# Feed-forward of a diffusion trunk on eight cores: spread convolution taps, an unsplit context down-product, and a token-major end

## The edit

The taps of the next tile's convolution stand between the other operations of VectorE's list, and the down-weight subtraction is made one tile earlier. The down-weights are kept in seven buffers, unsplit. The context part of the down-product is made from them without a split, for four tiles at a time, each on its own 32 columns of TensorE, and the four parts are added by one matmul with a constant. Before the first up-product, TensorE spreads the gate over tokens and turns `h` to token-major; ScalarE copies both out. The latent end then runs on rows of tokens: gate, residual, sum of squares, root, scale and two row stores; the context has a store of its own. In the SSD scan one clearing of semaphores moves from between its two halves to behind them. Of the removed code, what the functions above show is mostly left out here.

```diff
-STORED = {"m": 16 * 2, "ssd": 16 * 3, "ml": 16 * 4, "y": 16 * (4 + KD)}
+STORED = {"m": 16 * 2, "ssd": 16 * 3, "ml": 16 * 4, "y": 16 * (4 + 3)}
...
@@ -1214,6 +1214,7 @@
...
+        opened = len(OPEN)
...
-        opened = len(OPEN)
         ssd_states(nc, a, k, g, scr, o, x, b, snap, sf, f, early)
+        ssd_forward(nc, a, k, g, scr, x, b, snap, sf, f, branch, ml)
         clear_sems(nc, opened)
-        ssd_forward(nc, a, k, g, scr, x, b, snap, sf, f, branch, ml)
...
-        NU, WR, DR, YR, LAG, READY = 2 * FT, UP_RING, 3, 3, 1, UP_RING - 1
-        PER_BANK = 3
+        NU, WR, DR, SR, YR, LAG, READY = 2 * FT, UP_RING, 7, 3, 3, 1, UP_RING - 1
+        STRIPS = 4
...
         u = ctx.enter_context(nc.sbuf_tensor("u2", [P, KD, 2, M], F32R))
...
-        F_LO = slice(OWN_L, 2 * OWN_L), slice(2 * OWN_L + SEL, 2 * OWN)
-        F_FROM = slice(0, OWN_L), slice(OWN_L, OWN)
+        dh = ctx.enter_context(nc.sbuf_tensor("wh_d", [P, SR, D], F32R))
...
+        fx = ctx.enter_context(nc.sbuf_tensor("fx", [P, YR, 2, OWN_L], F32R))
+        fc = ctx.enter_context(nc.sbuf_tensor("fc", [P, 2 * STRIPS, GROUP], F32))
...
+        h_tok = ctx.enter_context(nc.sbuf_tensor("h_tok", [P, 2, 512], F32))
+        g_tok = ctx.enter_context(nc.sbuf_tensor("g_tok", [P, 2, 512], F32))
+        n_tok = ctx.enter_context(nc.sbuf_tensor("n_tok", [P, 2, 512], F32))
...
         dacc = ctx.enter_context(nc.psum_tensor("dacc", [P, 2, 512], F32))
-        cacc = ctx.enter_context(nc.psum_tensor("cacc", [2 * SEL, 2, 512], F32))
...
+        cacc = ctx.enter_context(nc.psum_tensor("cacc", [P, 2, 512], F32))
+
+        c_tok, square = dr[:, 1, :], dr[:, 2, :]
+        c_sum, ss = uacc[:, 0, 0:KD * SEL].rearrange("p (i n) -> p i n", i=KD), uacc[:, 1, 0:SEL]
...
+        def group(q):
+            return range(STRIPS * q, min(STRIPS * q + STRIPS, FT))
+
+        GROUPS = -(-FT // STRIPS)
+        DOWN_AT = {min(2 * f + 4, NU - 1) if f >= 3 else 2 * f + 1: [] for f in range(FT)}
+        for f in range(FT):
+            DOWN_AT[min(2 * f + 4, NU - 1) if f >= 3 else 2 * f + 1].append(f)
...
-                if i % 2 == 1:
-                    f = i // 2
+                for f in DOWN_AT.get(i, ()):
                     if f >= DR:
                         sp.wait_ge(d_lo, f - DR + 1)
+                        sp.wait_ge(ctx_done, (f - DR) // STRIPS + 1)
                     sp.dma_start(dr[:, f % DR, :], a["w_down"][f]).then_inc(d_in[f % DR], 16)
-            for i in range(KD):
-                sp.wait_ge(y_ready, i + 1)
-                sp.dma_start(o["y"][:, i, :], h[:, i, OWN0:M]).then_inc(o["stored"], 16)
+            sp.dma_start(n_tok[:, :, :], a["final_norm"].rearrange("p (b n) -> p b n", b=2)).then_inc(norm_in, 16)
+            for b, ready in enumerate((y_ready, t_scale)):
+                sp.wait_ge(ready, 1)
+                sp.dma_start(o["y"][:, b * 512:(b + 1) * 512], n_tok[:, b, :]).then_inc(o["stored"], 16)
+            sp.wait_ge(c_y, 1)
+            sp.dma_start(o["yc"], hc[:, :, :]).then_inc(o["stored"], 16)
...
+                if f == 0:
+                    pe.wait_ge(held, 2)
                 g_, first, last = f % YR, f == 0, f == FT - 1
-                both = slice(F_HI[1].start, F_LO[1].stop)
-
-                for x, w, dst, start, stop in ((F_HI[0], dh, dacc, first, False), (F_HI[0], dl, dacc, False, False),
-                                               (F_LO[0], dh, dacc, False, last), (both, dh, cacc, first, False),
-                                               (F_HI[1], dl, cacc[0:SEL], False, last)):
-                    for n in range(2):
-                        m = pe.matmul(dst[:, n, :], fx[:, g_, x], w[:, f % DR, n * 512:(n + 1) * 512], start=start,
-                                      stop=stop, skip_group_check=True)
-                m.then_inc(down_done, 1)
-
+                for n in range(2):
+                    cols = slice(n * 512, (n + 1) * 512)
+                    for x, w, start, stop in ((0, dh, first, False), (1, dh, False, False), (0, dl, False, last)):
+                        m = pe.matmul(dacc[:, n, :], fx[:, g_, x, :], w[:, f % SR, cols], start=start, stop=stop)
+                    if last:
+                        m.then_inc(half_done, 1)
+                if not last:
+                    m.then_inc(down_done, 1)
+
+            def down_context(q):
+                pe.wait_ge(f_hi, group(q)[-1] + 1)
+                if q == 0:
+                    pe.wait_ge(held, 4)
+                for n in range(2):
+                    for f in group(q):
+                        s = f % STRIPS
+                        m = pe.matmul(cacc[GROUP * s:GROUP * (s + 1), n, :], fc[:, f % (2 * STRIPS), :],
+                                      dr[:, f % DR, n * 512:(n + 1) * 512], start=(q == 0), stop=(f + STRIPS >= FT),
+                                      skip_group_check=True)
+                m.then_inc(ctx_done, 1)
+
+            for i in range(KD):
+                pe.matmul(dacc[:, i // 4, (i % 4) * P:(i % 4 + 1) * P], spread(k["mod"][:, 40 + i, 1:2], [P, P]),
+                          const(k, "ident"), start=True, stop=True, skip_group_check=True).then_inc(turned, 1)
+            for i in range(KD):
+                pe.transpose(cacc[:, i // 4, (i % 4) * P:(i % 4 + 1) * P], h[:, i, OWN0:OWN0 + OWN_L],
+                             const(k, "ident")).then_inc(turned, 1)
 
             pe.wait_ge(w_hi, READY)
             pe.wait_ge(w_lo, READY)
...
-            for f in range(FT - LAG, FT):
-                down(f)
-
+                    if (f - LAG) % STRIPS == STRIPS - 1:
+                        down_context((f - LAG) // STRIPS)
+            down_context(GROUPS - 1)
+            down(FT - 1)
+
+            pe.wait_ge(c_out, 2)
             for i in range(KD):
...
+                m = pe.matmul(c_sum[:, i, :], c_tok[:, i * P:(i + 1) * P], const(k, "strips", n=SEL), start=(i == 0),
+                              stop=True, skip_group_check=True)
+            m.then_inc(c_summed, 1)
+            pe.wait_ge(c_square, 1)
+            pe.matmul(ss, const(k, "ones"), sumc[:, :], start=True, stop=True).then_inc(c_ss, 1)
 
...
+                if f >= SR:
+                    act.wait_ge(down_done, f - SR + 1)
+                act.activation(dh[:, f % SR, :], dr[:, f % DR, :], ACT.Copy).then_inc(d_hi, 1)
...
+                act.activation(dst[:, 1:1 + OWN_R, 1:1 + GRID_W], rows[:, 2:2 + OWN_R, :], ACT.Copy)
+                act.activation(dst[:, 1 + OWN_R, 1:1 + SEL], src[:, CONTEXT], ACT.Copy)
                 for n, r in enumerate((0, GR - 1)):
-                    act.activation(dst[:, r, 1:1 + GRID_W], rows[:, n, :], ACT.Copy,
-                                   scale=place[:, FC["rows"] + n:FC["rows"] + n + 1])
-                act.activation(dst[:, 1:1 + OWN_R, 1:1 + GRID_W], rows[:, 2:2 + OWN_R, :], ACT.Copy)
-                act.activation(dst[:, 1 + OWN_R, 1:1 + SEL], src[:, CONTEXT], ACT.Copy).then_inc(g_evac, 1)
+                    m = act.activation(dst[:, r, 1:1 + GRID_W], rows[:, n, :], ACT.Copy,
+                                       scale=place[:, FC["rows"] + n:FC["rows"] + n + 1])
+                m.then_inc(g_evac, 1)
...
-                for dst, t in zip(F_HI, F_FROM):
-                    m = act.activation(fx[:, f % YR, dst], own(y[:, f % YR, :, :])[:, t], ACT.Copy)
-                m.then_inc(f_hi, 1)
+                if f >= 2 * STRIPS:
+                    act.wait_ge(ctx_done, f // STRIPS - 1)
+                yf = own(y[:, f % YR, :, :])
+                act.activation(fc[:, f % (2 * STRIPS), 0:SEL], yf[:, OWN_L:OWN], ACT.Copy)
+                act.activation(fx[:, f % YR, 0, :], yf[:, 0:OWN_L], ACT.Copy).then_inc(f_hi, 1)
...
+
+            act.wait_ge(turned, 2 * KD)
+            for n, (dst, src) in enumerate(((g_tok, dacc), (h_tok, cacc))):
+                for b in range(2):
+                    act.activation(dst[:, b, :], src[:, b, :], ACT.Copy).then_inc(held, 1)
             for f in range(FT):
                 if f and 2 * f + READY + 1 < NU:
                     high(2 * f + READY + 1)
-                silu(f)
                 if f:
                     high_down(f)
                 if f + 1 < FT:
                     evac(f + 1)
+                silu(f)
                 first_half(f)
                 if 2 * f + READY + 2 < NU:
                     high(2 * f + READY + 2)
                 act_high(f)
 
...
+            act.activation(spare[:, :], const(k, "eps"), ACT.Sqrt)
+            act.wait_ge(ctx_done, GROUPS)
+            act.activation(c_tok[:, 0:512], cacc[:, 0, :], ACT.Copy).then_inc(c_out, 1)
+            for b in range(2):
+                act.wait_ge(t_ready, b + 1)
+                act.activation(square[:, b * 512:(b + 1) * 512], h_tok[:, b, :], ACT.Square,
+                               accum_out=sums[:, b:b + 1]).then_inc(t_square, 1)
+            act.wait_ge(s_added, 1)
```

(194 more changed lines are left out.)

15 lines of the change are left out of this document (removed).

## The program it belongs to

```python
def conv_ffn(u, lp, on_grid):
    g, val = _split(u @ lp['w_up'], (D_FF, D_FF))     # D_FF = 2816
    if on_grid:   # latent tokens: depthwise 3x3 on rows of 64
        ...
        g = dwconv2d(...)
    else:         # context tokens: width 3
        g = dwconv1d(g, lp['ffn_conv_w'][1], lp['ffn_conv_b'])
    return (jax.nn.silu(g) * val) @ lp['w_down']

# trunk_layer, after the mixer
u = rmsnorm(h, lp['norm_ffn']) * (1.0 + scale2) + shift2
h = h + gate2 * conv_ffn(u, lp, on_grid)
# and after the layer
y = rmsnorm(h, final_norm)
```

## Where the time went without the edit

| | |
|---|---|
| time, median of 3 (lowest, highest) | 1059.43 us (1059.35, 1059.81) |
| span of the profiled execution, slowest core | 1057.1 us |
| spans of the eight cores | 1043.4 to 1057.1 us |
| 920 to 960 us: TensorE, VectorE, ScalarE, GpSimd busy | 39.94, 36.97, 24.77, 5.53 of 40 us |
| granted clock in that stretch | 1.00 |
| granted clock 1030 to 1040, 1040 to 1057 us | 0.83, 0.66 |

### Its profile

One profiled execution on the slowest core, in us unless ns is written; L12 is line 12 of the kernel. 1 busy time (PEld: TensorE's weight loads), 2 busy tenths in 40 slices (PEclk: granted clock), 3 DMA queues, 4 the chain that ended last, 5 costly groups with the idle time before them and its releaser, 6 DMA issues. The chain is left out here.

```text
span 1057.1 us, 14972 instructions; the slowest of 8 cores (1043.4 to 1057.1 us)
## 1 busy us (share of the span) xinstructions
PE 931.5 (88%) x5763; PEld 809.0 (77%) x5763; DVE 550.6 (52%) x931; ACT 420.0 (40%) x846; POOL 202.2 (19%) x231
## 2 busy tenths in 40 slices
PE   4699999989999999999696888598498878999996
PEld 1378999969989999888564667487398776888884
DVE  2434366753023434010035974255758569999984
ACT  4353322231146544120023213344554456565652
POOL 0300000000001111101053722231335301111110
PEclk9699999989999999999887888588699889999997
DMA  8732444454454776223165206320254335666620
GB/s 264 246 120 89 161 164 161 138 195 158 164 204 155 227 221 212 88 69 100 40 188 181 83 1 172 119 89 1 91 194 154 127 139 180 215 202 208 213 80 23
DMA packets 63830, 154.24 MB, mean 146 GB/s; under 512 B 6096, under 2 KB 30688, under 8 KB 63072
## 3 DMA queue, kind: packets, MB, share of 16 engines
q1 hardware_dynamic: 58064, 132.39, 39.5%
q0 software_dynamic: 5696, 20.91, 5.0%
HBM read 132.97 MB, written 20.30 MB: 145 GB/s over the span
## 5 line engine op out<-in xcount | busy, mean ns | idle before, releaser
L992 DVE TENSOR_TENSOR wl<-raw,wh 128x1024 fp32r<-128x1024 f32 x58 | 70.9, 1225 | 187.8 <-ACT wh L876 187.5
L269 PE MATMUL acc<-uh,wh 128*128 128x274 f32 (+3 forms) x616 | 164.3, 321 | 1.3 <-issue 1.3
L269 PE MATMUL acc<-uh,wl 128*128 128x274 f32 (+3 forms) x616 | 162.4, 318 | 0.0
L269 PE MATMUL acc<-ul,wh 128*128 128x274 f32 (+3 forms) x616 | 162.3, 318 | 0.0
L269 PEld LDWEIGHTS acc<-uh,wh 128*128 128x128 f32 x616 | 114.5, 191 | 15.8 <-issue 15.6
L269 PEld LDWEIGHTS acc<-ul,wh 128*128 128x128 f32 x616 | 115.4, 190 | 0.0
L269 PEld LDWEIGHTS acc<-uh,wl 128*128 128x128 f32 x616 | 115.2, 190 | 0.0
L876 ACT ACTIVATE wh<-raw 128x1024 fp32r<-128x1024 f32 x58 | 61.3, 1059 | 104.9 <-DMA raw<-in_w_in_ch 96.7
L2580 PE MATMUL acc_o<-a_hi,wh_o 128*128 128x274 f32 x192 | 59.6, 311 | 13.1 <-DVE a_lo L2606 11.0
L2959 DVE SCALAR_TENSOR_TENSOR y<-gp,par,y 128x128 f32<-128x128 f32 (+1 forms) x176 | 64.8, 368 | 7.4 <-ACT gp L2871 1.9
L2776 PE MATMUL uacc<-u,wh_u 128*128 128x274 f32 x176 | 52.7, 299 | 6.1 <-DVE u L2947 5.1
(11 more groups left out here) (417 smaller groups left out, 1991.5 us busy)
## 6 DMA issues: line engine op xcount, KB each, us to landing
raw<-in_w_in_ch SPq DMA_DIRECT2D x53, 512.0 KB, 5.5
raw_u<-in_w_up SPq DMA_DIRECT2D x44, 512.0 KB, 5.0
raw<-in_w_ada SPq DMA_DIRECT2D x38, 512.0 KB, 6.6
raw<-in_w_o SPq DMA_DIRECT2D x24, 512.0 KB, 4.4
raw_d<-in_w_down SPq DMA_DIRECT2D x22, 512.0 KB, 4.3
scr_xbc<-branch POOLq DMA_DIRECT2D x10, 576.0 KB, 9.0
raw<-scr_xbc SPq DMA_DIRECT2D x9, 640.0 KB, 6.2
wa<-in_w_ada SPq DMA_DIRECT2D x10, 512.0 KB, 10.9
```

Source lines behind the costliest of these rows:

```text
L269: ins = pe.matmul(acc[:, bank, 0:n], w, act[:, kt, t0:t0 + n], start=(kt == 0 and s), stop=(last_k and e))
L992: dve.tensor_tensor(lo, w, hi.bitcast(F32), ALU.subtract).then_inc(lo_done, 1)
```

## Timing with the edit

Run time went down by 2.6%.

The changed kernel is faster: against the kernel before the ratio is 0.9738, with a 95% interval of 0.968 to 0.9797. The median of its six executions is 1040.77 us, where six of the kernel before have 1059.99 us; single executions go from 1029.34 to 1113.5 us, since in three of them one die ran at a lower clock and took longer; the ratio leaves those out, and the other three took 1029.34 to 1035.39 us. By the ratio the change brings 27.8 us (1059.99 x 0.0262; 21.5 to 33.9 us by the interval). The profiled execution took 1034.57 us.

The account below looks back on a forecast made before the run. The prediction took VectorE and TensorE to share the limit of a 7.58 us tile, with TensorE setting about 6.95 us after the change. Its sum was 1059.4 - 13 (tiles) - 11 (end) - 1 (last down-products) + 3 (start) = 1037 us, range 1030 to 1047 us.

Parts of the forecast that it names:

- VectorE's list, forecast 6.8 us per tile: Feed-forward tile on VectorE: from 7.58 us to about 6.8 us, with subtractions between the taps hiding most latencies.
- 0.6 us of latencies off: Between VectorE's taps: independent instructions start some 0.1 us earlier than dependent ones, so about 0.6 us per tile goes.
- 0.2 us of stall: VectorE's tile: a stall of some 0.2 us waiting for ScalarE's down-weight copy, set against the latency gain.
- TensorE's list, forecast 6.95 us per tile: Feed-forward tile on TensorE: after the context product's change, TensorE sets the tile at about 6.95 us.
- 0.92 us of split matmuls: TensorE's tile: four split context matmuls, 0.46 us for each two, leave the list.
- 0.54 us of strips: TensorE's tile: two unsplit context matmuls come in on four overlapping strips, 0.27 us net each.
- 0.15 us more for weight loads and waits: TensorE's tile: some 0.15 us of weight loads and waits goes along with the context product's gain of about 0.4 us.
- the strongest counter-case: Strips do not overlap: TensorE about 0.7 us longer per tile, start costs 6 us, kernel near 1068 us; slower 0.04.
- the tiles at 13 us: Feed-forward tiles: about 13 us gained over 20 tiles, with TensorE setting about 6.95 us each.
- the start at 3 us: Start of the feed-forward: sixteen small matmuls and four copies cost about 3 us.
- The end, forecast 11 us and 1 us: After the last matmuls: token-major path of about 9 us saves 11 us; the two last down-products save 1 us.
- The moved clearing of semaphores, forecast nothing: SSD scan: moving the semaphore clear was counted as costing and gaining nothing.

## Review

### Why the prediction was right, with sizes that were off

**The main cause.** The kernel gains 26.8 us in the feed-forward, 200.8 to 174.0 us on the profiled cores: about 16 us in the 21 tile periods (156.6 to 140.6 us) and about 12 us behind the last SiLU (27.2 to 15.2 us), less 1.2 us at the start. In the steady tiles of the kernel before, VectorE set 7.58 us, and TensorE's list was close behind it. With the context product split again and the rest changed, TensorE was busy all the time and a tile took 7.32 us; with the taps put back into one block and the rest changed, 7.59 us; with both undone, 7.58 us; in the changed kernel, 6.96 us. So the new order of VectorE's and ScalarE's lists alone is worth about 6 us in 21 periods, the unsplit context product alone nothing, both together 15.5 us: once VectorE's list is shorter than 7.32 us, TensorE's has to fall too. Which part of the new order gives how much is not shown: taps, down-weight subtraction and ScalarE's order were put back together.

**Direction and range.** 1037 us was forecast with 1030 to 1047 us; the median is 1040.77 us, and by the ratio to the kernel before the gain is 27.8 us where 22.4 us were forecast. The feed-forward accounts for 26.8 us of that: the tiles gave 3.0 us more than forecast and the start cost 1.8 us less, and the end gave what was forecast.

**VectorE's list, forecast 6.8 us per tile.** It is 6.75 us (944.04 to 950.79), but the forecast's terms do not add up to it: 0.6 us of latencies off and 0.2 us of stall on make 7.18 us out of 7.58 us, and 6.88 us if the old wait of 0.30 us for the up-weight copy goes as well. Measured, 0.62 us of latency went between the taps, 0.33 us with the three subtractions and the two value operations, and the wait of 0.30 us; a stall of 0.42 us came in, as two taps and the wait behind them hold 1.07 us (947.60 to 948.67), where two such taps alone hold 0.39 and 0.26 us. The forecast had the taps' latency right, had half of the stall and did not count the other two. A tap of 128x128 whose follower needs its result holds 0.39 us of the queue and otherwise 0.26 us; one of 128x192 holds 0.45 and 0.33 us (in the kernel before, taps of one block start at 870.09, 870.54, 870.99 and 871.38). Of the stall, the down-weight subtraction at 948.67 starts as ScalarE's copy ends at 948.64, as forecast. The Trainium skill, "VectorE: DVE Perf Modes", section "The DRAIN you can't avoid", says that a semaphore after each of eight copies cost nothing extra; here a tap that waits on the one before costs about 0.1 us more than one that doesn't, and this measurement decides.

**TensorE's list, forecast 6.95 us per tile.** In the steady part four tiles take 27.82 us, 6.96 us each. That this was met to 0.01 us is luck. The forecast took TensorE's need before as the whole 7.58 us, took 0.92 us of split matmuls away, put 0.54 us of strips in and took 0.15 us more for weight loads and waits, which no row shows; that makes 7.05 us, not 6.95 us. The runs show a need of 7.32 us with the split product, so 0.26 us of the 7.58 us was slack and the unsplit product took 0.36 us off. The price of the strips was right: a group of four tiles lengthens TensorE's round by 2.07 us (8.51 less 6.44 us), 0.52 us per tile. With the four tiles on one strip the group took 7.05 us instead of 1.92 us and a steady tile 8.24 us, so the strongest counter-case, strips that do not overlap, did not happen. Its price was right in the steady tile, 0.7 us above the kernel before, where one strip gave 0.66 us. Its sum was not: it made the whole kernel some 9 us longer than before, and on one strip the feed-forward took 201.1 to 201.4 us, against 200.8 us before. The lead of TensorE in the first tiles took about half of the difference, and a start that cost 1.2 and not 6 us the other half.

**What failed: the tiles at 13 us.** They gave 16.0 us. The forecast took 7.58 less 6.95 us for 20 tiles. The first periods run at VectorE's 6.75 us while TensorE spends its lead, and the 20 periods fell from 150.0 to 135.8 us, 14.2 us. The last period fell from 6.6 to 4.8 us, which the forecast left out: in the new order VectorE's last up-weight subtraction, 1.2 us, is made ahead of it, and it waits 0.29 us instead of 0.61 us for ScalarE's copy of the down-weight.

**What failed: the start at 3 us.** It cost 1.2 us (17.0 to 18.2 us from VectorE's first instruction to the first SiLU), and only a part of it for what the forecast named, sixteen small matmuls and four copies. With these kept and the taps put back into one block, the start took 17.3 to 17.4 us, some 0.3 us more than before; the other 0.9 us came with the new order of VectorE's and ScalarE's lists, in which ScalarE copies the second tile's gate and loads its table (875.71 to 876.99) directly ahead of the first SiLU at 877.00. The sixteen matmuls moved the first up-product by 1.45 us only, from 2.35 to 3.80 us after VectorE's first instruction, since TensorE had waited there for VectorE. It then ran less of its way at the lower clock: with TensorE at work from 858.62 us on, matmuls of 274 columns started 0.23 us apart until about 864.5 us before; with TensorE at work from 858.77 us on, until 863.6 us in the changed kernel; and 0.13 us apart from there (granted clock from 850 to 870 us: 0.83 and 0.91). ScalarE's first copy of a gate began 12.1 us after VectorE's first instruction, not later than the 12.8 us before.

**The end, forecast 11 us and 1 us.** From the last down-matmul on 10.2 us went (19.8 to 9.6 us), and 1.8 us before it. Some of the 1.8 us is TensorE's clock: from 1031 to 1035 us it was 0.60 in the kernel before, and pairs of 512-column matmuls of the down-product started 0.85 us apart, where at 1.00 in the changed kernel they start 0.46 us apart. With both tile changes undone the tail was 16.9 to 17.1 us, so the end's gain is its own and was rightly counted beside the tiles. The path behind the last matmul was forecast at about 9 us and took 9.6 us; VectorE was held up there by GpSimd, as told below.

**The moved clearing of semaphores, forecast nothing.** From the last matmul of the first scan half to the first of the second pass 6.2 to 6.7 us before and 5.2 to 6.7 us after; from the end of the second half to the next branch 6.0 to 6.9 us before and 6.7 to 7.6 us after. Medians over the eight cores are 6.55 and 6.3 us, and 6.9 and 7.55 us, so it costs about 0.4 us. That was read from the two traces; no kernel with this part alone was run.

### What to carry to other kernels

Where two engines are each within a few tenths of the period, price both after the change and take the longer one; undoing one part then tells little of what it would bring alone. A TensorE that shows 39.94 of 40 us busy can still have slack: here its list needed 7.32 us of a period of 7.58 us. An in-order list of dependent small operations is shortened by putting independent ones between them (here five of seven such neighbours, 0.62 us), as long as what they wait for is ready. Fill and drain of a pipeline follow other limits than its steady period and are worth a line of their own in the sum.

### What the runs showed of the hardware that was not expected

VectorE's additions with two SBUF inputs stretched while GpSimd multiplied. At the end of the changed kernel an addition of 128x144 took 1.26 us (1026.18 to 1027.44) under a GpSimd multiplication that ran from 1026.00 to 1027.27; the same shape right after it took 0.31 us. An addition of 128x512 took 1.33 us under the first such multiplication, where the one before it, with GpSimd idle, took 0.69 us. Together that is about 1.6 us on the way to the end. In the tiles two taps took 0.94 us instead of about 0.74 us while GpSimd's subtraction ended, but there VectorE had to wait for ScalarE anyway. It can also be GpSimd that is held: its subtraction of 128x128 took 1.19 us where it began at 946.81 under VectorE's up-weight subtraction of 946.47, which kept its 1.22 us, and 0.45 us at 1019.73 with VectorE idle. Where two such instructions overlap in these rows, the one that began later was stretched; the spans of GpSimd are rough. The Trainium skill, "GPSIMD Engine Reference", section "1. Specifications", says that GpSimd's SBUF interfaces are shared with VectorE and contend with instructions that have two SBUF inputs; these rows agree. No kernel without the overlap was run, so the 1.6 us are read from durations alone.
